# A fused attention, convolution and mLSTM kernel: other row counts in the last pair of heads, and six small edits

## The chip, the cores and the metric

The kernel runs on one core of a Trainium2 chip. The core has a matrix engine (TensorE, PE in the profile; PEld is its weight load), a vector engine (VectorE, DVE), an activation engine (ScalarE, ACT), GpSimd (POOL) and SyncE (SP), which here only issues transfers. They run side by side and are held together by semaphores. The metric is the time of one execution on the device in microseconds (us), lower is better.

## The reference

Two blocks one after the other, on 512 tokens of 1024 features. The first is an attention block with three kinds of attention of eight heads on one set of queries (compressed keys, selected keys, a window) and a sliding-window attention of eight more heads:

```python
mod = c @ w_ada[l] + b_ada[l]
shift, scale, gate = jnp.split(mod, 3, axis=-1)
h = rms_norm(x, g_pre[l]) * (1.0 + scale[:, None, :]) + shift[:, None, :]
proj = h @ w_in[l]
...
o_a = gts[0] * o_cmp + gts[1] * o_slc + gts[2] * o_win
y_a = (merge_heads(o_a) * jax.nn.silu(z_a)) @ w_o_nsa[l]
...
y_b = (merge_heads(o_b) * jax.nn.silu(z_b)) @ w_o_swa[l]
m_a, m_b = jnp.split(merge, 2, axis=-1)
y = (jax.nn.sigmoid(m_a) * y_a + jax.nn.sigmoid(m_b) * y_b) @ w_out[l]
x = x + gate[:, None, :] * rms_norm(y, g_post[l])
```

The compressed keys and values come from a small network over blocks of 32 tokens: `jax.nn.silu(flat @ w1) @ w2`. The second block puts 16 meta tokens ahead, then a gated short convolution and an mLSTM mixer, each on a normed input and added to the residual, and a last norm:

```python
for i in range(DEPTH_2):
    u = _rmsnorm(h, norm_w[i])
    if i % N_MIXERS == 0:
        h = h + _short_conv_mixer(u, conv_in_w[j], conv_w[j], conv_out_w[j])
    else:
        h = h + _mlstm_mixer(u, mlstm_in_w[j], mlstm_gate_b[j], mlstm_head_norm_w[j], mlstm_out_w[j])
h = _rmsnorm(h, final_norm_w)
```

## The kernel before

Everything lies transposed: features on the 128 partitions, tokens along the free dimension, so a [1024, 512] matrix is eight tiles `k` of 128 x 512. Each engine has a program of its own, written out by hand, and waits for the others by semaphores; no scheduler changes the order.

**Weights.** All large weights come as a stream of chunks of 128 x 2048, two buffers in turn. SyncE loads a chunk into `raw`; ScalarE copies it rounded into `w_hi` in two halves (`chunk_lands_and_splits`, line 404); GpSimd subtracts for `w_lo` in four pieces (`low_parts`, line 331), and the end of a chunk's pieces starts the load of the next but one. Every product is made of three matmuls, high by high, low by high, high by low (`group`, line 416). Such a group for one `k` and one tile is called a row here. TensorE waits with `rows_ready` for the piece of `w_lo` that a row needs.

**First stage.** TensorE projects chunk after chunk. For the compression network VectorE gathers the input in `cin` (`compression_input`, line 1434), ScalarE rounds it (`compression_input_high`, line 1056), VectorE fills a rest of the buffer with zeros (line 1440) and subtracts for the low part (line 1442), and TensorE's `compress` (line 636) starts when that is there.

**Attention.** The heads are handled in four pairs (`pair`), each in eight steps `s`: query block `s // 2`, head `s % 2`. In each step TensorE turns the probabilities (lines 747 to 753), makes the scores of the next step (line 715), and multiplies the turned probabilities with the values (lines 767 to 773). VectorE adds the position terms and takes the maxima of the next step (lines 1511 to 1520), ScalarE exponentiates (line 1090). So that TensorE has work meanwhile, rows of projections are put in between: slot 0 of a step ahead of the turning, slot 1 behind the scores of the next step and ahead of the values. `fill_schedule(tiles, rows_at)` deals them out: `rows_at[2 * s + slot]` is the number of rows. In the first three pairs 64 rows are dealt out, in the last pair 48, and 8 of them stand ahead of its first step in both kernels. ScalarE splits a new chunk at the steps in `SPLIT_AT`, and reads a finished tile out (`tile_out`) in the step and slot in which its last row stands.

**Output projections.** `wo_tile` makes 16 tiles of four rows, `w_out_tile` 8 tiles of eight rows. A tile lies in a bank of PSUM until VectorE (lines 1612 and 1617) or ScalarE (lines 1166 and 1167) has read it; `s_wo_out` and `s_out_out` count the reads. `wo_bank(k, x)` and `lin_outs` say which bank.

**Norm and residual.** With the last tiles the squares are added up (`norm_add_dve`), TensorE sums them over the partitions (line 454), ScalarE takes the root (line 468), VectorE inverts (line 475), TensorE spreads the result over all partitions (`norm_spread_pe`, line 483). The gate of the reference (`gate`) is summed on VectorE in four parts (`lane_sums`, lines 1350 and 1353), totalled by TensorE (line 831) and multiplied into `gpost`. Then VectorE runs a loop over `k`: product (line 1645), addition to the residual (line 1647), and the low part `low_u` for the next stage (line 1640), which needs ScalarE's high part (line 1173). The last norm of the kernel is made the same way; its spread runs twice, into two banks, one for ScalarE's copy (line 1321), which GpSimd uses for two of the eight output tiles, and one for VectorE (line 1919), which makes the other six.

## Time and profile before

| | |
|---|---|
| median of 3 runs | 1523.7 us (1522.71 to 1528.69) |
| the profiled execution | 1522.71 us, of it the span from first to last instruction 1521.0 us |
| PE busy in the span | 1481.1 us, 97% |
| DVE busy | 733.2 us, 48% |
| POOL busy | 600.1 us, 39% |
| ACT busy | 529.5 us, 35% |
| chain of work that ended last | PE 89%, DVE 5%, issue 2%, POOL 2%, ACT 1% |

The stages in the span: the first stage to about 104 us, the four pairs of heads from there to 398 us (the last one from 338.5 on), the output projections to 490, the residual and the first tiles of the convolution to 538, the convolution to 971, the mLSTM to 1495 and the end. Matmuls are pipelined: the trace draws one on 512 columns as 0.40 us long, and the next may start 0.23 us after it. So a stretch in which TensorE shows no idle time may still hold small delays, and the distances between starts say more than the durations.

### The profile page before, as it was taken

To read this page: it belongs to the slowest core of one execution; us is meant where nothing else is said; L and a number is where in the kernel's file an instruction comes from. 1 tells how busy PE (TensorE), PEld (TensorE's weight loads), DVE (VectorE), ACT (ScalarE), POOL (GpSimd) and SP (SyncE) were. 2 spreads that over 40 slices of the span, in tenths; PEclk is the share of its full clock that TensorE was granted. 3 is DMA by queue.
4 is the path that set the end of the run, shared out by engine and by line. 5 is a ranking of instruction groups with operands and counts; after the bars stand their busy time and mean duration, and the time that the engine had idled before them with its cause. 6 is when DMAs were issued, how large, how long until landed. Compare 5 with 4: busy or idle time off the path is not lost.

```text
span 1521.0 us, 24675 instructions
## 1 busy us (share of the span) xinstructions
PE 1481.1 (97%) x9414; PEld 1330.0 (87%) x9414; DVE 733.2 (48%) x1550; ACT 529.5 (35%) x947; POOL 600.1 (39%) x488
## 2 busy tenths in 40 slices
PE   5999999999999899999999999999999999999997
PEld 3778888888877899999999999998888889889886
DVE  6646666667667743324324221343623533352364
ACT  5544434443424432232232223333323322332333
POOL 5763132321354253353443444434333343433331
PEclk9999999999999999999999999999999999999998
DMA  9341111111344122322322222232222132212211
GB/s 375 112 138 56 56 57 53 61 49 56 111 154 151 56 88 83 107 83 83 110 83 83 90 92 95 83 98 66 83 88 90 62 110 83 89 63 83 84 56 56
DMA packets 23509, 139.76 MB, mean 92 GB/s; under 512 B 3353, under 2 KB 3353, under 8 KB 7586
## 3 DMA queue, kind: packets, MB, share of 16 engines
q1 hardware_dynamic: 18624, 128.46, 23.8%
q10 hardware_dynamic: 4834, 10.60, 2.1%
q8 instruction: 35, 0.57, 0.2%
q14 instruction: 16, 0.13, 0.0%
HBM read 136.93 MB, written 2.11 MB: 91 GB/s over the span
## 4 chain that ended last, share of the span: by engine, by line
PE 89%; DVE 5%; issue 2%; POOL 2%; ACT 1%; DMA 0%; DVEq 0%; POOLq 0%; ACTq 0%
PE lin L416 74%; PE aux L969 3%; PE aux L770 2%; PE aux L715 1%; PE aux L941 1%; PE aux L416 1%; POOL w_lo L331 1%; PE aux L773 1%; PE lin L715 1%; PE aux L747 1%; PE aux L483 1%; DMA residual<-x_t 0%; PE aux L950 0%; POOL x_lo L366 0%; PE aux L454 0%
## 5 line engine op out<-in xcount | busy, mean ns | idle before, releaser
L331 POOL TENSOR_TENSOR w_lo<-w_raw,w_hi 128x512 fp32r<-128x512 f32 x448 | 577.9, 1321 | 894.6 <-ACT w_hi L404 894.6
L416 PE MATMUL lin<-x_hi,w_hi 128*128 128x512 f32 (+2 forms) x2056 | 555.4, 324 | 12.0 <-DVE x_lo L1383 5.3
L416 PE MATMUL lin<-x_lo,w_hi 128*128 128x512 f32 (+2 forms) x2056 | 549.2, 322 | 0.0
L416 PE MATMUL lin<-x_hi,w_lo 128*128 128x512 f32 (+2 forms) x2056 | 548.9, 321 | 0.0
L416 PEld LDWEIGHTS lin<-x_hi,w_hi 128*128 128x128 f32 x2056 | 340.4, 189 | 44.3 <-issue 7.4
L416 PEld LDWEIGHTS lin<-x_hi,w_lo 128*128 128x128 f32 x2056 | 340.1, 189 | 29.7
L416 PEld LDWEIGHTS lin<-x_lo,w_hi 128*128 128x128 f32 x2056 | 339.3, 188 | 27.0 <-issue 1.0
L404 ACT ACTIVATE w_hi<-w_raw 128x1024 fp32r<-128x1024 f32 x224 | 223.9, 1049 | 116.3 <-PE lin L416 112.3
L1090 ACT ACTIVATE prob<-prob,neg_max 128x31 f32<-128x31 f32 (+6 forms) x128 | 60.2, 471 | 131.1 <-DVE neg_max L1520 131.1
L1665 DVE TENSOR_TENSOR conv_in<-conv_c_gate,lin 128x272 f32<-128x272 f32 (+1 forms) x30 | 11.6, 427 | 187.9 <-PE lin L416 187.9
L416 PE MATMUL lin<-mix,w_hi 128*128 128x512 f32 x256 | 80.6, 396 | 0.2 <-DVE mix L1865 0.2
L1191 ACT ACTIVATE squares<-conv_tanh 128x528 f32<-128x528 f32 x16 | 10.3, 645 | 159.1 <-DVE conv_tanh L1683 159.1
L416 PEld LDWEIGHTS lin<-mix,w_hi 128*128 128x128 f32 x256 | 48.0, 188 | 12.2 <-issue 0.6
L416 PE MATMUL lin<-conv_lo,w_hi 128*128 128x272 f32 (+1 forms) x256 | 52.1, 285 | 0.0
L416 PE MATMUL lin<-conv_hi,w_lo 128*128 128x272 f32 (+1 forms) x256 | 52.1, 285 | 0.0
L416 PE MATMUL lin<-conv_hi,w_hi 128*128 128x272 f32 (+1 forms) x256 | 52.1, 285 | 0.0
L416 PE MATMUL lin<-mix,w_lo 128*128 128x512 f32 x128 | 50.6, 395 | 0.0
L1907 DVE TENSOR_TENSOR residual<-residual,lin 128x512 f32<-128x512 f32 x32 | 22.0, 686 | 56.7 <-PE lin L416 56.6
L1801 DVE TENSOR_TENSOR qk_T<-u_rstd,lin 128x512 f32<-128x512 f32 x16 | 11.0, 688 | 67.0 <-PE lin L416 67.0
L1520 DVE TENSOR_REDUCE neg_max<-prob 128x1 f32<-128x31 f32 (+6 forms) x128 | 40.5, 378 | 1.1
L770 PE MATMUL aux<-values,prob_T 128*128 128x64 f32 x320 | 41.0, 275 | 0.0
L1799 DVE TENSOR_TENSOR v_T<-u_rstd,lin 128x272 f32<-128x272 f32 (+1 forms) x32 | 12.3, 426 | 59.2 <-PE lin L416 59.2
(346 smaller groups left out, 1878.7 us busy)
## 6 DMA issues: line engine op xcount, KB each, us to landing
w_raw<-wstream SPq DMA_DIRECT2D x112, 1024.0 KB, 4.7
ada_shift_scale<-w_ada SPq DMA_DIRECT2D x8, 1024.0 KB, 20.3
ada_gate<-w_ada_gate ACTq DMA_DIRECT2D x4, 1024.0 KB, 5.7
residual<-x_t ACTq DMA_DIRECT2D x1, 2048.0 KB, 9.1
out_t<-residual ACTq DMA_DIRECT2D x6, 256.0 KB, 2.9
residual<-x_t SPq DMA_DIRECT2D x1, 1280.0 KB, 7.4
neg_m<-row_store ACTq DMA_DIRECT2D x4, 256.0 KB, 3.2
e_m<-row_store ACTq DMA_DIRECT2D x4, 256.0 KB, 3.2
```

The costliest lines, as they stand in the source:

```text
L331: eng.tensor_tensor(wlo[h][:, cols], raw[h][:, cols], whi[h][:, cols].bitcast(F32), ALU.subtract).then_inc(s_lo, 1)
L404: a.activation(whi[h][:, cols], raw[h][:, cols], ACT.Copy).then_inc(s_hi, 1)
L416: ins = t.matmul(o, w[half][:, c0:c0 + P], x(k, t0, cnt), start=(n == 0), stop=(n == 3 * kts - 1))
L483: ins = t.matmul(aux[bank + b][:, o:o + ln], rcol[0:ln, j:j + 1].to_broadcast([ln, P]), ident[0:ln, 0:ln], start=True, stop=True)
L715: ins = eng.matmul(out, q_parts[:, x, e, qs], part, start=(part is high), stop=(part is low))
L747: eng.transpose(b[0][:, P * j:P * j + P], prob[:, P * j:P * j + P], ident[:])
L770: eng.matmul(o[:, DH * (x + 1):DH * (x + 2)], prob_T[:, 512 * x + P * j:512 * x + P * j + P], v_of(tile, j, e), start=(j == 0), stop=(j == i))
L773: ins = eng.matmul(o[:, 3 * DH:4 * DH], prob_T[:, 1152 + P * j:1152 + P * j + P], v_of(V_B, i - 1 + j, e), start=(j == js[0]), stop=(j == 1))
L969: ins = eng.matmul(h_bank(x)[:, t0:T1], v_part[0:ln, j, fs], a_part[0:ln, j, t0:T1], start=(j == 0 and p == 0), stop=(j == NST - 1 and p = ...
L1090: ins = act(probs[e][:, p0:p1], probs[e][:, p0:p1], ACT.Exp, bias=nmaxs[:, e, x:x + 1], accum_out=prob_ss[:, e, x:x + 1])
L1520: ins = eng.tensor_reduce(nmaxs[:, e, x:x + 1], prob[:, p0:p1], AX.X, ALU.max, negate=True)
L1907: tt(res[:, j, META:T2], res[:, j, META:T2], out_bank(j), ALU.add).then_inc(s_mlo_out, 1)
```

## The change

The row counts in the last pair of heads are other ones, with the same sum. Six small edits: `wo_bank` and the output tiles of `w_out_tile` use four banks in turn, and the waits count reads of the tile four before in place of two before; the total of the norm `n1` is made in two parts with the gate totals in between, and the gates are used in two halves (`post_gate`), the second one inside the residual loop ahead of k = 4; in that loop `low_u(k - 1)` stands ahead of the addition; `compression_input_high(0)` stands ahead of the split of the fourth chunk; the zero fill of line 1440 waits for the input and not for ScalarE; the last norm is spread once, and VectorE waits for ScalarE's copy of it.

```diff
         def wo_bank(k, x):
-            return aux[x] if k == 1 else lin[x][:, 0, :]
+            return aux[x] if k % 2 else lin[x][:, 0, :]
...
-        FILL = {False: fill_schedule(8, [8] + 14 * [4] + [0]), True: fill_schedule(6, [8] + 5 * [2] + 10 * [3])}
+        FILL = {False: fill_schedule(8, [8] + 14 * [4] + [0]), True: fill_schedule(6, [8] + 3 * [2, 4] + 4 * [2, 3] + [2])}
...
                         j = 4 * c + 2 * m + x
-                        if c > 1 or m:
-                            eng.wait_ge(s_wo_out, j - 1)
-                        else:
-                            eng.wait_ge(s_wo_out, x + 1)
+                        eng.wait_ge(s_wo_out, j - 3)
                         wo_tile(c, m, x).then_inc(s_chunk if m and x else s_wo, 1)
...
-                return group(eng, (j // 2) % 2, (j % 2) * P, 256, KD, lin_outs(j % 2, TB1),
+                return group(eng, (j // 2) % 2, (j % 2) * P, 256, KD, [(out_bank(j), TB1[0])],
...
-                eng.wait_ge(s_wo_out, 15 + j)
+                eng.wait_ge(s_wo_out, 13 + j)
...
-                eng.wait_ge(s_out_out, j - 1)
+                if j >= 4:
+                    eng.wait_ge(s_out_out, j - 3)
...
-            for c in range(N_GATE):
+            def gate_total(c):
                 eng.wait_ge(s_gate_sum, c + 1)
                 for j in range(2):
-                    ins = eng.matmul(aux[0][:, 2 * c + j:2 * c + j + 1], gate_acc[:, c, P * j:P * j + P], ones[:, 0:1],
+                    ins = eng.matmul(aux[c // 2][:, 2 * c + j:2 * c + j + 1], gate_acc[:, c, P * j:P * j + P], ones[:, 0:1],
                                      start=True, stop=True)
-            ins.then_inc(s_gate_tot, 1)
-            norm_total_pe(eng, n1, TB1, KD)
+                return ins
+
+            eng.wait_ge(n1.added, KD - 2)
+            total_columns(eng, ssum, TB1, lambda j: aux[2], last=False)
+            gate_total(0)
+            eng.wait_ge(n1.squared, KD)
+            total_columns(eng, sq[:, (KD - 1) % 2, :], TB1, lambda j: aux[2], first=False).then_inc(n1.total, 1)
+            gate_total(1).then_inc(s_gate_tot, 1)
             norm_spread_pe(eng, n1, TB1)
+            gate_total(2)
+            gate_total(3).then_inc(s_gate_tot, 1)
...
-            norm_spread_pe(eng, n4, TB1, bank=3)
             norm_spread_pe(eng, n4, TB1)
...
             chunk_lands_and_splits(eng, START["proj"] + 2)
+            compression_input_high(0)
             chunk_lands_and_splits(eng, START["proj"] + 3)
-            compression_input_high(0)
...
-                    act(sq[:, g, 0:T1], lin[g][:, 0, 0:T1], ACT.Square, scale=0.5).then_inc(n1.squared, 1)
-                    act(m_a[:, j, :], lin[g][:, 0, 0:T1], ACT.Copy, scale=0.5).then_inc(s_out_out, 1)
+                    act(sq[:, g, 0:T1], out_bank(j), ACT.Square, scale=0.5).then_inc(n1.squared, 1)
+                    act(m_a[:, j, :], out_bank(j), ACT.Copy, scale=0.5).then_inc(s_out_out, 1)
...
-            act(rstd[:, 0:T1], aux[3][:], ACT.Copy).then_inc(s_rstd, 1)
+            act(rstd[:, 0:T1], aux[2][:], ACT.Copy).then_inc(s_rstd, 1)
...
-                eng.wait_ge(s_cin_hi, src + 1)
+                eng.wait_ge(s_cin, src + 1)
                 own.up(ts(cin_parts[src][:, :, 0, 2 * NC:64], cin[:, :, 0, 0:64 - 2 * NC], 0.0, None, ALU.mult))
                 own.settle()
+                eng.wait_ge(s_cin_hi, src + 1)
...
                 for k in (2 * c, 2 * c + 1):
-                    norm_add_dve(eng, n1, k, T1, KD)
-            eng.wait_ge(s_gate_tot, 1)
-            own.up(tt(mod[:, 16:24], aux[0][:, 0:8], bada[:, 16:24], ALU.add))
-            own.settle()
-            own.up(tt(gpost[:], gpost[:], mod[:, 16:24], ALU.mult))
+                    if k < KD - 1:
+                        norm_add_dve(eng, n1, k, T1, KD)
+
+            def post_gate(half):
+
+                ks = slice(4 * half, 4 * half + 4)
+                eng.wait_ge(s_gate_tot, half + 1)
+                own.up(tt(mod[:, 16 + ks.start:16 + ks.stop], aux[half][:, ks], bada[:, 16 + ks.start:16 + ks.stop], ALU.add))
+                own.settle()
+                own.up(tt(gpost[:, ks], gpost[:, ks], mod[:, 16 + ks.start:16 + ks.stop], ALU.mult))
+                own.settle()
+
             norm_invert_dve(eng, n1, TB1)
+            post_gate(0)
...
+                if k == KD // 2:
+                    post_gate(1)
                 own.up(stt(aux[3][:], m_a[:, k, :], gpost[:, k:k + 1], aux[2][:], ALU.mult, ALU.mult))
+                if k:
+                    low_u(k - 1)
                 own.settle()
                 tt(res[:, k, META:T2], res[:, k, META:T2], aux[3][:], ALU.add).then_inc(s_x1, 1)
-                if k:
-                    low_u(k - 1)
...
-            eng.wait_ge(n4.spread, 2)
+            eng.wait_ge(n4.spread, 1)
+            eng.wait_ge(s_rstd, 2)
```

In the last pair the rows in slot 1 and in slot 0 of the next step are thus 2 and 2, 2 and 2, 2 and 3, 3 and 3 (four times) and 3 at the end before, and 2 and 4 (three times), 2 and 3 (four times) and 2 now.

TensorE's order in the last pair, at the turning of step 1 (lines 747 and 749), as the difference between the two kernels; `aux` and `lin` are PSUM banks, `x_hi`, `x_lo` the activations, `w_hi`, `w_lo` the weights:

```order
 L416 MATMUL lin<-x_hi,w_lo 128x512
+L416 MATMUL lin<-x_hi,w_hi 128x512
+L416 MATMUL lin<-x_lo,w_hi 128x512
+L416 MATMUL lin<-x_hi,w_lo 128x512
+L416 MATMUL lin<-x_hi,w_hi 128x512
+L416 MATMUL lin<-x_lo,w_hi 128x512
+L416 MATMUL lin<-x_hi,w_lo 128x512
 L747 MATMUL aux<-ident,prob 128x128
 L749 MATMUL lin<-ident,prob 128x128
```

Two rows more stand ahead of the turning; at step 2 it is the same, and one more ahead of that of step 3. TensorE's order in a late step, behind the scores and ahead of the product with the values (lines 767 and 770):

```order
 L416 MATMUL lin<-x_lo,w_hi 128x512
 L416 MATMUL lin<-x_hi,w_lo 128x512
-L416 MATMUL lin<-x_hi,w_hi 128x512
-L416 MATMUL lin<-x_lo,w_hi 128x512
-L416 MATMUL lin<-x_hi,w_lo 128x512
 L767 MATMUL aux<-vc_tok,prob_T 128x64
 L770 MATMUL aux<-values,prob_T 128x64 x6
```

One row is gone there, and likewise in the steps around it. ScalarE's order in the first stage, before:

```order
L404 ACTIVATE w_hi<-w_raw 128x1024 [waits chunk_done,raw_full1]
L404 ACTIVATE w_hi<-w_raw 128x1024
L1056 ACTIVATE cmp_in_hi_lo<-cmp_in 128x16x62 [waits cmp_in]
L1051 ACTIVATE keys_hi_twice<-aux 64x512 [waits proj_tile]
L1051 ACTIVATE keys_hi_twice<-aux 64x512 x3
```

and now (the lines of the changed kernel have other numbers):

```order
L1061 ACTIVATE cmp_in_hi_lo<-cmp_in 128x16x62 [waits cmp_in]
L404 ACTIVATE w_hi<-w_raw 128x1024 [waits chunk_done,raw_full1]
L404 ACTIVATE w_hi<-w_raw 128x1024
L1056 ACTIVATE keys_hi_twice<-aux 64x512 [waits proj_tile]
L1056 ACTIVATE keys_hi_twice<-aux 64x512 x3
```

The rounding of the compression input has moved ahead of the split of a chunk.

## Rows read from the trace of the kernel before

**Rows 1.** The page's busy time, share of the span and instructions of each engine.
```profile
PE 1481.1 (97%) x9414; PEld 1330.0 (87%) x9414; DVE 733.2 (48%) x1550; ACT 529.5 (35%) x947; POOL 600.1 (39%) x488
```
**Rows 2.** What TensorE waited for in the whole span: us, times, longest.
```profile
PE aux L747 <- ACT prob L1090: 1.4, 2, 1.0
...
PE lin L416 <- DVE tmp L1612: 0.6, 1, 0.6
PE lin L416 <- ACT merge_a L1167: 0.5, 1, 0.5
```
**Rows 3.** First stage, in order of time: start, length, instruction, idle time before.
```profile
48.76 3.07 DVE L1434 TENSOR_TENSOR cmp_in<-lin,small_inputs 64x248 f32<-64x248 f32 x8 [7.50 <-PE lin L416]
...
50.66 10.97 POOL L331 TENSOR_TENSOR w_lo<-w_raw,w_hi 128x512 fp32r<-128x512 f32 x8 [5.32 <-ACT w_hi L404]
52.32 2.01 ACT L404 ACTIVATE w_hi<-w_raw 128x1024 fp32r<-128x1024 f32 x2 [0.79 <-PE aux L416]
54.23 1.02 ACT L1056 ACTIVATE cmp_in_hi_lo<-cmp_in 128x992 fp32r<-128x992 f32 x1
...
55.79 2.20 DVE L1442 TENSOR_TENSOR cmp_in_hi_lo<-cmp_in,cmp_in_hi_lo 128x992 fp32r<-128x992 f32 x1
...
58.04 0.38 PE L636 MATMUL aux<-w_hi,cmp_in_hi_lo 128*126 128x256 f32 x1 [2.14 <-DVE cmp_in_hi_lo L1442]
```
**Rows 4.** Last pair: turnings, exponentials, GpSimd's pieces; line 1552's min/median/max; idle weight loads.
```profile
350.95 0.44 PE L747 MATMUL aux<-ident,prob 128*128 128x128 f32 x2 [1.02 <-ACT prob L1090]
...
357.91 0.38 PE L747 MATMUL aux<-ident,prob 128*128 128x128 f32 x2
...
358.74 5.01 POOL L331 TENSOR_TENSOR w_lo<-w_raw,w_hi 128x512 fp32r<-128x512 f32 x4 [15.07 <-ACT w_hi L404]
...
365.21 0.19 ACT L1090 ACTIVATION_READ_ACCUMULATOR prob<-prob,neg_max 128x1 f32 x1
...
365.60 0.49 PE L747 MATMUL aux<-ident,prob 128*128 128x128 f32 x3
...
374.10 0.49 PE L747 MATMUL aux<-ident,prob 128*128 128x128 f32 x3
...
382.83 0.66 PE L747 MATMUL aux<-ident,prob 128*128 128x128 f32 x4
...
392.42 0.66 PE L747 MATMUL aux<-ident,prob 128*128 128x128 f32 x4
...
L1552 DVE TENSOR_TENSOR coef<-coef,gates_pair x8: 162/164/1152, 340.0 to 395.2; 128x3 f32<-128x3 f32 x8
...
PEld aux L747 <- ACT prob L1090: 3.1, 4, 1.5
```
**Rows 5.** The chain that ended last, one piece: start, length, line and count.
```profile
416.08 38.59 PE lin L416 x165
```
**Rows 6.** The norm and the residual loop, in order of time.
```profile
490.83 1.28 ACT L468 ACT_TABLE_LOAD   x1
...
492.30 0.27 ACT L468 ACTIVATE rstd_columns<-aux,eps 128x4 f32<-128x4 f32 x1 [0.19 <-PE aux L454]
...
503.31 0.76 DVE L1640 SCALAR_TENSOR_TENSOR x_lo<-residual,small_inputs,x_hi 128x528 fp32r<-128x528 f32 x1
503.43 0.74 ACT L1173 ACTIVATE x_hi<-residual,small_inputs 128x528 fp32r<-128x528 f32 x1 [0.81 <-DVE residual L1647]
...
504.77 0.69 DVE L1647 TENSOR_TENSOR residual<-residual,aux 128x512 f32<-128x512 f32 x1
```
**Rows 7.** The end, in order of time; then output transfers from 1512 us, 40 slices.
```profile
1510.47 3.04 PE L483 MATMUL aux<-ident,rstd_columns 128*128 128x128 f32 x16 [0.74 <-DVE rstd_columns L475]
1511.84 0.60 ACT L1321 ACTIVATE rstd<-aux 128x512 f32<-128x512 f32 x1 [0.42 <-PE aux L483]
...
1513.55 4.04 DVE L1919 SCALAR_TENSOR_TENSOR residual<-residual,small_inputs,aux 128x512 f32<-128x512 f32 x6 [3.14 <-PE aux L483]
...
GB/s 0 0 0 0 0 0 0 0 0 0 0 64 382 364 401 346 373 392 392 410 419 410 364 392 410 373 373 382 391 373 382 382 401 392 410 319 27 0 0 0
```

## The prediction

> **What bounds the kernel now.** I read the page first: TensorE (PE) is busy for 97% of the span [rows 1]. So a change can only pay where TensorE stands still, and the second view is the list of what TensorE waited for. It holds few entries, and three of them lie at places that this change touches: 1.4 us for the exponentials (line 1090), 0.6 us for line 1612 and 0.5 us for line 1167 [rows 2]. A fourth is the wait for the subtraction of line 1442 early on, 2.14 us [rows 3]. In the last pair of heads the weight loads of the turnings stood idle four times, 3.1 us in all [rows 4]. Then come the timelines of these five places and of the end of the kernel. All sums are made against the profiled execution: its time is 1522.7 us, and its span 1521.0; the median of the runs, 1523.7, is 1.0 us above it.
>
> **Part A, the compression input (two of the six small changes).** TensorE starts the compression at 58.04 after 2.14 us of idle time, because VectorE's subtraction (55.79, 2.20 us) waits for ScalarE's high part (54.23, 1.02 us), and that one stands behind the split of the next weight chunk (52.32, 2.01 us), though its input was done at 48.76 + 3.07 = 51.83 [rows 3]. After the change ScalarE begins the high part at 51.87 and ends it at 52.9; the zero fill of line 1440 is then done before, beside it. The subtraction runs from 52.9 and ends by 55.1, ahead of the end of TensorE's gate matmuls (58.04 - 2.14 = 55.90), so the stall goes. Its size is 2.14 us and the 0.17 that the trace hides of each stall, since a matmul is drawn 0.40 us long where the next could start after 0.23: 2.3 us. What is late next: the low parts of the next chunk on GpSimd. The moved split ends 0.6 later, at 54.9, but GpSimd is busy with the chunk before until 50.66 + 4 x 1.25 = 55.7, so that costs nothing. But the subtraction and GpSimd's pieces do not run beside each other: eight pieces took 10.97 us where four take 5.01 elsewhere [rows 3, 4], so one of them was stretched by about 1 us, and the subtraction took 2.20. With the subtraction now among the first four pieces, the first piece of the next chunk ends near 58.2 (50.66, five pieces and 1.3 us in which it is held) instead of 56.9, and TensorE, which would want it at 57.7, waits 0.5. Behind this, the next projection's first piece follows a split that waits for TensorE itself, so it moves along. I take 2.0 us gained; the ends are 1.7 (that wait in full and a little more) and 2.4 (none of it).
>
> The Trainium skill, "SBUF — State Buffer", section "Who interferes with whom", says that a VectorE instruction with two SBUF inputs and a GpSimd instruction that reads SBUF exclude each other, the later one blocked until the first ends. The trace agrees (2.20 us for the subtraction, 1 us too much in the eight pieces); without this rule part A would be 2.3 us, with it 1.8 to 2.0.
>
> **Part B, the last pair of heads (the named change).** Eight steps; in each TensorE turns the probabilities (line 747), makes the scores of the next step, does some rows of projections (slot 1), multiplies with the values and does more rows (slot 0 of the next step). One row is three matmuls at 38.59 / 165 = 0.234 us, 0.70 us [rows 5]. Beside this runs a chain that no row can shorten: turning, scores, VectorE's maxima, ScalarE's exponentials, next turning. Where the chain is longer than TensorE's work, TensorE stalls. Before, it stalls ahead of step 2 by 1.19 us (350.95: 1.02 of idle time and the hidden 0.17) and ahead of step 1 by 0.51 (the other of the two entries, 0.34, and 0.17) [rows 2, 4]. Of the four idle weight loads two more are left; a load may idle 0.27 us before TensorE loses anything (1.5 at most, where 1.19 was lost), so the four are 3.1 - 4 x 0.27 = 2.0 us of stall, and 0.33 falls to steps 6 and 7, about half each. Between two turnings lie 4, 4, 5, 6, 6, 6, 6 rows before, and 6, 6, 6, 5, 5, 5, 5 after. The early steps get two rows more, 1.4 us each: both early stalls go, a gain of 1.7. The late steps lose one row, 0.70 us each, and that is a cover taken away. The turnings start at 357.91, 365.60, 374.10, 382.83 and 392.42, so the late steps took 7.69, 8.50, 8.73 and 9.59 us. The chain of the first was ready at 365.21 + 0.19, 7.5 us after its start; the last two steps were bound by it, and for the second I take 7.8, between them, since it works on longer rows than the first and shorter ones than the third. TensorE's work with five rows is 6.99, 7.80, 7.85 and 8.74. The new stalls are 0.55, 0.05, 0.88 and 0.85, 2.3 us, plus 0.05 in the last step, where two rows just cover the copies. So the pair loses 2.35, gets back 1.7 and 0.33 (the old late stalls are contained in the new ones): 0.3 us slower. One more term: GpSimd's four pieces from 358.74 [rows 4] start 1.0 us after the exponentials of step 3 end; after the change that is 0.6 us later against the turning, and VectorE's small product of line 1552, which takes 0.16 us as a rule and 1.15 at most [rows 4], will fall into a piece that is half done. That is the nearest price, about 0.6 us, on the chain of a step that is now bound by it: 1.0 us slower for part B. The ends: 2.0 us faster, if the late chain is shorter than I read it, and 1.6 slower, if line 1552 pays its full 1.15.
>
> The same rule of the skill is behind the 0.6: line 1552 has two SBUF inputs. Without it part B would be 0.3 us slower.
>
> **Part C, four banks in turn for both output projections.** Before, a tile waits until the tile two before it was read out. That cost 0.6 us of idle time once on line 1612 and 0.5 once on line 1167 [rows 2]; the modelled length of a matmul hides 0.17 of each, and the first matmul behind a stall is 0.11 slower. That is 0.83 and 0.75, 1.6 us. After the change the reads waited for are those of the tile four before, at least 2.8 us earlier (a tile of four rows). Later work follows TensorE, so the gain stays. Ends: 0.8 (one of the two replaced by another wait) and 1.7.
>
> **Part D, the norm ahead of the convolution stage.** The totals of the norm are made earlier, beside the gates. But ScalarE's root waits for its table load too, 490.83 + 1.28 = 492.11, and it started at 492.30 [rows 6]: 0.17 us gained. In the residual loop VectorE's low part now stands ahead of the addition. The low part of k = 3, which released TensorE at 504.07 (503.31 + 0.76) [rows 6], comes 0.5 earlier by the order, but the second half of the gates (two tiny products and their waits, 0.4 us, an estimate from the 0.16 us of line 1552 and the signals between) now stands ahead of it. Behind that TensorE needs for a tile 18 matmuls on 528 columns, about 2.2 us, and VectorE 0.69 + 0.76 + 0.76 less small overlaps: no stall, with no margin. I take 0.15 gained, between 0.5 gained and 0.4 lost.
>
> **Part E, the end.** One spread instead of two: the second half of the 3.04 us of line 483 goes, VectorE starts when ScalarE's copy ends (1511.84 + 0.60) instead of at 1513.55 [rows 7], 1.0 us earlier. But the output transfers run at 350 to 410 GB/s from the first to the last slice [rows 7], and GpSimd's first tile, behind the same copy (1512.44 + 1.28 for its multiplication), doesn't come earlier. Only the start moves, from that tile to VectorE's first, near 1513.2. I take 0.55, between 0.4 and 1.0.
>
> **The sum.** -2.0 + 1.0 - 1.6 - 0.15 - 0.55 = -3.3 us. From the profiled time that is 1519.4, from the median 1520.4; I say 1519.9. The bounds of the terms together reach from 7.6 gained to 0.5 gained, but they will not all fall on one side.
>
> **The rivals.** First, the late chain of the pair shrinks with the rows, since VectorE is free of the outputs earlier: part B gains its 2.0 us instead of losing 1.0, which gives 1516.9. Against it: in steps 3 to 6 VectorE sat idle before its first copy, so it is not what shortens. Chance 15%. Second, the gain of part A is swallowed at a later fixed point, such as the landing of a weight chunk: 1521.9. Against it: each transfer there is started by GpSimd's last piece of a chunk, which moves forward too, by less (0.6 us). 12%. Third, slower than before: in the residual loop the low part of tile k-1, now ahead of the addition of tile k, must wait for ScalarE's high part (0.74 us) each time [rows 6]. If the product ahead of it (as long as the low part) does not run beside ScalarE, a pass takes 0.69 + 0.74 + 0.76 + 0.76 and the signals, 3.0 us instead of 2.1; above 2.2 us per tile TensorE waits: 3 times 0.9 and 5 times 0.8, 6.7 us, which gives 1526.6. Against it: the product needs only VectorE's own addition. 4%. Fourth, the change does not do what it says: the rows pulled ahead wait for weights. Against it: the pieces from 358.74 on are the third chunk's, done 5.01 us later, and its first row is wanted two steps after that [rows 4]. Then 1521.5, 2%.
>
> **How the numbers follow.** The forecast, 1519.9, has 67%. Its own range is about 1517.5 to 1522.3. With the rivals the range is 1516.4 to 1523.2. What a measurement of this kernel can tell from no change is about 0.5%, 7.6 us: faster than 1516.1 needs the first rival and the good ends of the other parts, 5%; slower than 1531.3 needs the third and more, 2%; 93% lie between.
>
> **What would show each step right or wrong.** A: the first compression matmul starts by 55.9, and the projection behind it by 58.4. B: no wait ahead of steps 1 and 2 of the last pair, and waits of 0.5 to 1.2 us ahead of steps 4, 6 and 7; if those late waits are absent, B was wrong. C: the waits on lines 1612 and 1167 are gone and nothing stands in their place. D: the low part of k = 3 at most 0.6 us closer to the end of the output projection; a pass of the loop of 2.17 us. E: VectorE starts 0.1 us after ScalarE's copy, and the end comes 0.4 to 1.0 earlier behind it.

## The result, and the profile after

| | before | changed |
|---|---|---|
| median of 22 executions | 1527.4 us (1522.7 to 1531.5) | 1522.8 us (1522.0 to 1525.7) |
| ratio, 95% interval | | 0.998 (0.9972 to 0.9987) |
| the traced execution, span | 1521.0 us | 1520.2 us |

By the ratio the change makes the kernel faster by 0.2%, 3.0 us (2.0 to 4.3); the two medians are 4.5 us apart, and the two traces 0.7 us. The forecast was a gain of 3.3 us, so the size agrees; but the sum that gave it does not hold term by term. The time that was forecast, 1519.9 us, was 2.9 us too low, and the measured 1522.8 lies outside the forecast's own range of 1517.5 to 1522.3: the forecast started from 1523.2 (1519.9 and the 3.3), taken from three executions of the kernel before that lay at the low end of what it does, 4.2 us below its median here. Several numbers for one change are what the experiments had to explain.

Of the busy times, which stood in [rows 1] before, nothing can be read:

```profile
PE 1481.7 (97%) x9414; PEld 1331.5 (88%) x9414; DVE 734.4 (48%) x1551; ACT 529.4 (35%) x947; POOL 601.6 (40%) x488
```

What TensorE waited for in the changed kernel (us in total, times, longest) answers to [rows 2]: the waits on the two output projections are gone, the one on the exponentials has grown from 1.4 to 2.2, and two short ones on `w_lo` stand where one did.

```profile
PE lin L416 <- DVE x_lo L1654: 3.3, 2, 2.8
...
PE aux L747 <- ACT prob L1095: 2.2, 3, 0.9
...
PE lin L416 <- POOL w_lo L331: 0.7, 2, 0.4
```

**First stage** (timeline of the changed kernel: start, length, instruction, idle time before), against [rows 3]:

```profile
48.81 3.06 DVE L1439 TENSOR_TENSOR cmp_in<-lin,small_inputs 64x248 f32<-64x248 f32 x8 [7.49 <-PE lin L416]
...
51.90 1.04 ACT L1061 ACTIVATE cmp_in_hi_lo<-cmp_in 128x992 fp32r<-128x992 f32 x1 [0.33 <-DVE cmp_in L1439]
...
53.05 1.26 DVE L1448 TENSOR_TENSOR cmp_in_hi_lo<-cmp_in,cmp_in_hi_lo 128x992 fp32r<-128x992 f32 x1 [0.96 <-ACT cmp_in_hi_lo L1061]
...
50.70 11.02 POOL L331 TENSOR_TENSOR w_lo<-w_raw,w_hi 128x512 fp32r<-128x512 f32 x8 [5.32 <-ACT w_hi L404]
...
55.78 0.28 PE L636 MATMUL aux<-w_hi,cmp_in_hi_lo 128*126 128x256 f32 x1
```

The rounding starts at 51.90, the subtraction ends at 54.3, and the compression starts at 55.78 with no idle time. The eight pieces of GpSimd still take 11 us: only the subtraction is shorter (1.26 us for 2.20).

**Last pair**, against [rows 4]:

```profile
350.21 0.38 PE L747 MATMUL aux<-ident,prob 128*128 128x128 f32 x2
...
357.81 0.38 PE L747 MATMUL aux<-ident,prob 128*128 128x128 f32 x2
...
365.82 0.55 PE L747 MATMUL aux<-ident,prob 128*128 128x128 f32 x3 [0.88 <-ACT prob L1095]
...
382.53 0.66 PE L747 MATMUL aux<-ident,prob 128*128 128x128 f32 x4 [0.71 <-ACT prob L1095]
...
392.13 0.66 PE L747 MATMUL aux<-ident,prob 128*128 128x128 f32 x4 [0.66 <-ACT prob L1095]
...
359.84 0.66 DVE L1558 TENSOR_TENSOR coef<-coef,gates_pair 128x3 f32<-128x3 f32 x1
...
357.95 5.01 POOL L331 TENSOR_TENSOR w_lo<-w_raw,w_hi 128x512 fp32r<-128x512 f32 x4 [16.02 <-ACT w_hi L404]
```

The waits ahead of steps 1 and 2 are gone. Those ahead of 4, 6 and 7 are there, and line 1558 (1552 before) is held in one of GpSimd's pieces: 0.66 us for its usual 0.16.

**The norm and the residual loop**, against [rows 6]:

```profile
490.35 2.08 PE L483 MATMUL aux<-ident,rstd_columns 128*128 128x128 f32 x8 [0.40 <-DVE rstd_columns L475]
491.10 4.96 POOL L331 TENSOR_TENSOR w_lo<-w_raw,w_hi 128x512 fp32r<-128x512 f32 x4 [7.17 <-ACT w_hi L404]
...
492.52 0.76 DVE L1661 SCALAR_TENSOR_TENSOR aux<-merge_a,small_inputs,aux 128x512 f32<-128x512 f32 x1 [1.99 <-PE aux L483]
...
494.80 1.82 DVE L1654 SCALAR_TENSOR_TENSOR x_lo<-residual,small_inputs,x_hi 128x528 fp32r<-128x528 f32 x1
...
496.68 0.81 PE L416 MATMUL lin<-x_hi,w_hi 128*128 128x272 f32 x2 [2.75 <-DVE x_lo L1654]
```

Two things are new. The spread of the norm takes 2.08 us, where it took 1.16 before. And the first low part takes 1.82 us, where such an instruction takes 0.77: it was issued while GpSimd had its last piece to do (491.10 + 4.96 = 496.06) and ended 0.56 us behind it. The stretches of the same time (busy us of each engine, then PEclk, DMA share, GB/s) show the cause of the first: TensorE ran at half its clock, 1.2 in place of 2.4 GHz, from 490.1 on, when it had done nothing but one-column sums for 2.7 us and had then stood idle for 0.1 of the 0.4 us ahead of the spread. In the trace of before the clock fell at 494.1, when the spread was done.

```profile
486.00:490.00 4.00, 3.95 (x30) 3.59 (x29) 0.00 (x0) 2.56 (x5) 0.00 (x0) 1.00 0.52 215
490.00:494.00 4.00, 3.58 (x16) 3.49 (x16) 1.83 (x5) 1.97 (x3) 2.90 (x3) 0.51 0.00 0
```

**Lengths of stretches** are the measure from here on, since the clock leaves most of them alone; each is the distance between the starts of two of TensorE's instructions in a trace: (a) the first sum of the first norm to the projection behind the compression, (b) first turning of the last pair to the first matmul of the output projections, (c) from there to the last one, (d) from there to the first of the convolution, (e) from there to the first one on the third output tile, which stands behind the two rows of k = 3 and 0.73 us ahead of those of k = 4 (the texts on record call it the first on tile k = 4), (f) from the totals of that stage's norm to the spread of the next, (g) the spread of the last norm to the end of the span. The last column tells how long TensorE ran at half clock near the norm of (d). Ten of the seventeen traces are shown.

| trace | a | b | c | d | e | f | g | half clock |
|---|---|---|---|---|---|---|---|---|
| before | 46.68 | 59.60 | 91.16 | 8.63 | 7.76 | 456.4 | 10.51 | 6.8 |
| changed | 44.77 | 60.62 | 89.60 | 9.69 | 8.35 | 456.4 | 10.22 | 10.2 |
| before again | 46.65 | 59.60 | 91.16 | 9.85 | 7.82 | 456.4 | 10.05 | 10.2 |
| changed again | 44.75 | 60.59 | 89.61 | 8.45 | 8.39 | 456.4 | 10.75 | 6.8 |
| rows alone | 47.27 | 60.61 | 91.16 | 8.68 | 8.58 | 458.7 | 11.22 | 10.2 |
| rows undone | 44.73 | 59.60 | 89.57 | 8.46 | 8.38 | 458.7 | 9.83 | 6.8 |
| norm undone | 44.76 | 60.62 | 89.60 | 10.00 | 7.76 | 458.7 | 9.85 | 10.2 |
| banks alone | 46.68 | 59.63 | 89.60 | 9.85 | 7.79 | 458.8 | 10.29 | 10.2 |
| input alone | 44.74 | 59.65 | 91.15 | 8.63 | 7.75 | 458.7 | 10.33 | 6.8 |
| other rows | 44.77 | 58.72 | 89.59 | 8.45 | 8.61 | 458.7 | 10.77 | 10.2 |

The columns b and c repeat to 0.05 us where nothing that bears on them was edited. Column d has two values 1.2 us apart for one and the same kernel, by when the clock falls, and f has two values 2.3 us apart that go with no edit.

### The profile page after: what moved, and what is told of

The parts are those of the page before. It is cut to its first block, busy times and chain, and to the rows that moved or that the text cites. A ratio compares the mean times of both kernels' runs of the same rounds, so it can differ in the third digit from the quotient of the medians.

```text
span 1520.2 us, 24678 instructions
## 1 busy us (share of the span) xinstructions
PE 1481.7 (97%) x9414; PEld 1331.5 (88%) x9414; DVE 734.4 (48%) x1551; ACT 529.4 (35%) x947; POOL 601.6 (40%) x488
## 4 chain that ended last, share of the span: by engine, by line
PE 89%; DVE 5%; POOL 2%; issue 2%; ACT 2%; DMA 0%; DVEq 0%; POOLq 0%; ACTq 0%
PE lin L416 73%; PE aux L975 3%; PE aux L416 2%; PE aux L770 2%; PE aux L715 1%; PE aux L947 1%; POOL w_lo L331 1%; PE lin L715 1%; PE aux L773 1%; PE aux L747 1%; PE aux L483 1%; DMA residual<-x_t 0%; PE aux L956 0%; ACT prob L1095 0%; POOL x_lo L366 0%
## 5 line engine op out<-in xcount | busy, mean ns | idle before, releaser
L416 PE MATMUL lin<-x_hi,w_hi 128*128 128x272 f32 (+1 forms) x2032 | 546.1, 324 | 11.2 <-DVE x_lo L1388 5.6
L416 PE MATMUL lin<-x_lo,w_hi 128*128 128x272 f32 (+1 forms) x2032 | 539.8, 321 | 0.0
L416 PE MATMUL lin<-x_hi,w_lo 128*128 128x272 f32 (+1 forms) x2032 | 539.2, 320 | 0.0
L416 PEld LDWEIGHTS lin<-x_hi,w_hi 128*128 128x128 f32 x2032 | 335.9, 189 | 41.9 <-issue 7.4
L416 PEld LDWEIGHTS lin<-x_hi,w_lo 128*128 128x128 f32 x2032 | 335.7, 189 | 28.7
L416 PEld LDWEIGHTS lin<-x_lo,w_hi 128*128 128x128 f32 x2032 | 335.0, 188 | 26.0 <-issue 1.0
```

Source lines behind the costliest of these rows:

```text
L416: ins = t.matmul(o, w[half][:, c0:c0 + P], x(k, t0, cnt), start=(n == 0), stop=(n == 3 * kts - 1))
```

## The experiments

The times of whole executions (mean and median of 12 each, 34 of the changed kernel from two sets of runs, 146 of the kernel before from the five sets taken with the experiments; ratio of each to the kernel before on the same chip):

| kernel | mean | median | ratio (95% interval) |
|---|---|---|---|
| before | 1527.3 | 1527.7 | 1.0013 (1.0001 to 1.0025) |
| changed | 1523.5 | 1522.9 | 0.998 (0.9972 to 0.9987) and 0.9981 (0.9967 to 0.9995) |
| rows alone | 1528.5 | 1528.9 | 1.0011 (0.9996 to 1.0025) |
| input alone | 1525.9 | 1525.9 | 0.9991 (0.9978 to 1.0005) |
| banks alone | 1524.9 | 1524.6 | 0.998 (0.9964 to 0.9996) |
| norm alone | 1527.2 | 1526.8 | 0.9999 (0.9985 to 1.0014) |
| end alone | 1525.1 | 1525.2 | 0.9984 (0.9969 to 0.9999) |
| rows undone | 1522.2 | 1521.9 | 0.9972 (0.9958 to 0.9986) |
| input undone | 1526.0 | 1526.3 | 0.9989 (0.9978 to 1.0001) |
| norm undone | 1523.8 | 1523.8 | 0.9984 (0.9972 to 0.9996) |
| gates first | 1523.4 | 1522.7 | 0.9978 (0.9965 to 0.999) |
| low part behind | 1522.9 | 1522.5 | 0.9974 (0.9958 to 0.9989) |
| other rows | 1522.0 | 1522.2 | 0.9968 (0.9955 to 0.998) |
| other rows, norm undone | 1522.2 | 1522.7 | 0.9971 (0.996 to 0.9982) |
| other rows, low part behind | 1521.1 | 1521.0 | 0.9959 (0.9945 to 0.9973) |

A mean of 12 is uncertain by about 0.5 us, and the kernel before came out at 1.0013 against itself, with an interval that leaves 1 out, so a difference of 2 us in these columns can be none; the stretches tell smaller ones. The kernel before was also slower on the chip of the last three experiments (banks alone, end alone, and other rows with the low part behind: its mean there is 1528.2, on the other three 1526.5 to 1527.3).

### The kernel before and the changed one, once more

> The kernel before, once more, to learn how much of the measured 3.0 us is the spread of the kernel before itself: its runs lie between 1522.7 and 1531.5, those of the changed kernel between 1522.0 and 1525.7, while the two traces differ by only 0.73 us. Theory: the traces show the whole effect of the change (0.7 us) and the rest of the difference of the medians comes from executions in which the kernel before meets a delay that its trace does not hold; then a second trace of it, if it is a longer one, shows the extra microseconds in one or two places, most of all where the change also has an edit. Rival: the longer executions are evenly slower (a slightly lower clock), and no single place stands out. Ratio to the kernel before 0.999 to 1.001 by both.

> The changed kernel once more, for a second trace of it. Theory: the stages that hold no half clock repeat to 0.1 us (42.4 us to the compression, 60.6 for the last pair, 89.6 for the output projections, 0.0 to 0.1 us apart from the first trace), and what differs between executions is the stretches at half clock (at the norm, the end and between convolution and mLSTM) and the pace of the convolution, 456.4 or 458.7 us. Rival: other stages vary too, so that the comparison of single stretches says little. Ratio 0.997 to 0.999.

The second trace of the kernel before is 1.1 us longer than its first (span 1522.1), and the excess lies in the norm: the clock fell at 493.4, 0.2 us behind the start of the spread (d is 8.63 in one trace, 9.85 in the other). The delays do stand in single places, as the theory had it, but neither trace shows the 5 us between this kernel's lowest execution (1522.4) and its median, and the ratio, 1.0013, lies outside the forecast. The changed kernel's second trace repeats a, b and c to 0.03 us, as forecast, and has the short d: 8.45 us for 9.69. It pays elsewhere, with 3.4 us at half clock from 976.6 on, where the convolution passes into the mLSTM: from that spread to the one of the last norm it takes 535.4 us for 533.7. Seven of the seventeen traces have this second fall, and it costs 1.6 to 1.7 us in each. So the comparison of two traces, 0.7 us, was one draw out of many, and the difference of d in it, 1.06 us, no effect of the change.

### The row counts

```diff
-        FILL = {False: fill_schedule(8, [8] + 14 * [4] + [0]), True: fill_schedule(6, [8] + 5 * [2] + 10 * [3])}
+        FILL = {False: fill_schedule(8, [8] + 14 * [4] + [0]), True: fill_schedule(6, [8] + 3 * [2, 4] + 4 * [2, 3] + [2])}
```

> The kernel before with the new row counts alone. Theory: the late steps of the last pair are bound by the chain of maxima and exponentials, so TensorE waits about 1.0, 0.9 and 0.8 us ahead of steps 4, 6 and 7 (the first with 0.5 us for line 1552 held by a GpSimd piece), and the two early waits (0.5 and 1.2 us) are gone: the last pair is 1.0 us longer than before (0.7 to 1.3), ratio about 1.0007. Rival: the late waits come from something else in the changed kernel (its shifted first stage), then they are not there and the pair is 1.5 to 2 us shorter, ratio about 0.999.

On the kernel before, this line alone brings the waits ahead of steps 4, 6 and 7 (turnings, as above, and the waits):

```profile
361.28 0.38 PE L747 MATMUL aux<-ident,prob 128*128 128x128 f32 x2
...
369.28 0.55 PE L747 MATMUL aux<-ident,prob 128*128 128x128 f32 x3 [0.87 <-ACT prob L1090]
...
PE aux L747 <- ACT prob L1090: 2.2, 3, 0.9
```

The pair takes 60.61 us for 59.60. The rival, that the late waits come from the changed first stage, is out.

> The changed kernel with the row counts of before. Theory: the row counts cost 1.0 us wherever they stand, so from the first turning of the last pair to the output projection this kernel takes 59.6 us (changed kernel 60.6), with waits ahead of steps 1 and 2 instead of 4, 6 and 7; median about 1.0 us below the changed kernel's. Rival: the changed kernel's other edits shorten the same waits, and the counts are worth nothing there (within 0.3 us of 60.6).

Taken back in the changed kernel, the same line gives 59.60 again, and the mean falls by 1.3 us. The new row counts cost 1.0 us with the other edits and without them.

If each step takes the longer of TensorE's work and a chain that no row shortens, the table can be made better: six rows where the chain is long (steps 4, 6, 7 and 2), four or five where TensorE has more to do than the chain.

```diff
-        FILL = {False: fill_schedule(8, [8] + 14 * [4] + [0]), True: fill_schedule(6, [8] + 3 * [2, 4] + 4 * [2, 3] + [2])}
+        FILL = {False: fill_schedule(8, [8] + 14 * [4] + [0]), True: fill_schedule(6, [8] + [2, 2, 2, 4, 2, 3, 3, 3, 2, 3, 3, 3, 3, 3, 2])}
```

> The changed kernel with other row counts in the last pair: between the turnings 4, 6, 5, 6, 5, 6, 6 and 2 at the end. Theory (each step takes the longer of TensorE's work and a chain that no row shortens): waits of 0.5 us ahead of step 1, 0.0 to 0.3 ahead of step 4, 0.2 and 0.15 ahead of steps 6 and 7, 0.2 at the end, so 58.5 us for the pair (58.3 to 58.9), 1.1 us less than the kernel before and 2.1 less than the changed one. Rival: the chains grow again where rows are put (through VectorE's or GpSimd's work beside them), and the pair stays above 59.3.

```profile
342.71 0.33 PE L747 MATMUL aux<-ident,prob 128*128 128x128 f32 x1 [0.35 <-ACT prob L1095]
349.21 0.38 PE L747 MATMUL aux<-ident,prob 128*128 128x128 f32 x2
356.12 0.38 PE L747 MATMUL aux<-ident,prob 128*128 128x128 f32 x2
363.81 0.49 PE L747 MATMUL aux<-ident,prob 128*128 128x128 f32 x3
...
PE aux L747 <- ACT prob L1095: 0.4, 1, 0.4
```

One wait is left, ahead of step 1, and the pair takes 58.72 us, 0.9 less than before and 1.9 less than changed (58.5 was forecast). The model of the chain is good enough to make the table from it.

### The compression input

```diff
-            chunk_lands_and_splits(eng, START["proj"] + 3)
             compression_input_high(0)
+            chunk_lands_and_splits(eng, START["proj"] + 3)
...
-                eng.wait_ge(s_cin_hi, src + 1)
+                eng.wait_ge(s_cin, src + 1)
...
+                eng.wait_ge(s_cin_hi, src + 1)
```

> The kernel before with the two edits of the compression input alone. Theory: the stall of 2.1 us ahead of the compression costs more than its length in some executions, since TensorE's clock falls to half behind it (one trace of the kernel before with the new row counts shows 3.4 us at half clock from 59.4 on, and 1.6 us lost there). So the first stage is 1.8 us shorter in every execution, and the runs with the lowest mean clock (0.988 to 0.990, seen only in kernels that have that stall) are gone: median 2.5 to 3.5 us below the kernel before's, ratio 0.9977 to 0.9985. Rival: the fall comes from the norms alone; then the median is 1.8 us lower and runs with a mean clock of 0.989 or less remain.

> The changed kernel with the order of the compression input as before. Theory: the first stage is 1.8 us longer (44.7 us to the compression, 1.9 to the next projection), the clock falls behind the stall in some executions, and runs with a mean clock of 0.989 or less come back, as in the kernel before; median 2 to 3.5 us above the changed kernel's, 1525 to 1526.3. Rival: 1.8 us longer and nothing else, and the lowest mean clock stays at 0.991.

Stretch a is 44.74 us with the edit alone and 44.77 in the changed kernel, 46.68 without: 1.9 us, of which 0.1 goes in the stretch behind. The rest of the theory was that the stall costs more in some executions, through the clock. It does in two of the seven traces that have the stall. In the one with the input edit undone stretch a is 48.20 us, and the way from there to the last pair, with a second fall of the clock at 116, 1.4 us longer than in the changed kernel. In the one of the rows alone the clock fell behind it, and the projection came 0.6 us later for that, and the start of the last pair another 0.9 (stretches of that kernel; columns as above):

```profile
56.00:59.00 3.00, 0.85 (x8) 0.81 (x8) 2.96 (x3) 2.95 (x4) 3.00 (x2) 1.00 0.64 191
59.00:63.00 4.00, 4.00 (x18) 3.52 (x17) 3.88 (x6) 0.00 (x0) 2.76 (x3) 0.57 0.38 131
```

But the test that was named went against the theory: with the edit alone there still were executions with a mean clock of 0.990 and 0.989, and with it undone the lowest was 0.992. One of the changed kernel's own 22 had 0.990 too. The median with the edit alone fell by 1.8 us, as the rival had it; with it undone the median rose by 3.4, as the theory had it. The means give 1.4 and 2.5 us, which 1.8 fits as well.

### The four banks

```diff
-            return aux[x] if k == 1 else lin[x][:, 0, :]
+            return aux[x] if k % 2 else lin[x][:, 0, :]
...
-                eng.wait_ge(s_out_out, j - 1)
+                if j >= 4:
+                    eng.wait_ge(s_out_out, j - 3)
```

> The kernel before with the four banks in turn alone, both output projections. Theory: the two waits of the output projections are gone, the stage takes 89.6 us instead of 91.16, and the mean of the executions falls by the same 1.6 us (1 to 2.2), ratio 0.9985 to 0.9994. Rival: what the clock costs elsewhere changes with it (the norm then starts 1.6 us earlier), and the mean falls by 2.5 us or more, or by less than 0.5.

Column c: 89.60 us for 91.16, alone as in the changed kernel, and 89.57 to 89.61 in every trace with the edit. The mean is 2.4 us below the kernel before's, with an uncertainty of 0.8, and by the ratio on the same chip 3.1 us (0.6 to 5.5), so the times do not exclude the rival.

### The norm and the residual loop

> The changed kernel with its whole edit of the norm and the residual loop taken back (totals, gate halves, order in the loop). Theory: these edits cost 1.8 us (a spread at half the clock, the first low part held by a GpSimd piece, longer passes), so this kernel is 1.8 us faster than the changed one (1.4 to 2.1) in the stretch from the last matmul of the output projection to the first on tile k = 4 of the convolution. Rival: the loss is a matter of when the stretch starts against GpSimd's pieces and the weight loads, not of the order in it; then it stays within 0.5 us of the changed kernel's.

The theory, read from one pair of traces, fell, and the rival held: this stretch is 17.8 us long (d and e) where the changed kernel's is 18.0. The spread of the old order ran at half clock too:

```profile
490.73 2.07 PE L483 MATMUL aux<-ident,rstd_columns 128*128 128x128 f32 x8 [0.57 <-DVE rstd_columns L475]
497.05 0.81 PE L416 MATMUL lin<-x_hi,w_hi 128*128 128x272 f32 x2 [4.25 <-DVE x_lo L1638]
```

so the 0.9 us by which the changed kernel's spread was longer (2.08 for 1.16) was the clock's draw in that execution and not the order's doing. What the order does is seen between traces with the same 6.8 us at half clock: before, 8.63 + 7.76 = 16.39; rows undone, 8.46 + 8.38 = 16.84; and the totals behind it come 14.85 instead of 14.71 us later. That is 0.6 us of cost. The two traces with 10.2 us (before again, changed) give the same 0.6. Two rows of the kernel before, and then the trace with the row counts undone, show where:

```profile
494.03 0.76 DVE L1645 SCALAR_TENSOR_TENSOR aux<-merge_a,small_inputs,aux 128x512 f32<-128x512 f32 x1 [1.25 <-PE aux L483]
...
496.94 0.93 DVE L1640 SCALAR_TENSOR_TENSOR x_lo<-residual,small_inputs,x_hi 128x528 fp32r<-128x528 f32 x1
```

```profile
492.81 1.52 DVE L1654 SCALAR_TENSOR_TENSOR x_lo<-residual,small_inputs,x_hi 128x528 fp32r<-128x528 f32 x1
...
495.73 0.77 DVE L1654 SCALAR_TENSOR_TENSOR x_lo<-residual,small_inputs,x_hi 128x528 fp32r<-128x528 f32 x1
...
497.90 0.77 DVE L1654 SCALAR_TENSOR_TENSOR x_lo<-residual,small_inputs,x_hi 128x528 fp32r<-128x528 f32 x1
...
499.30 0.16 DVE L1642 TENSOR_TENSOR mod<-aux,small_inputs 128x4 f32<-128x4 f32 x1
499.49 0.16 DVE L1644 TENSOR_TENSOR small_inputs<-small_inputs,mod 128x4 f32<-128x4 f32 x1
...
500.36 0.76 DVE L1654 SCALAR_TENSOR_TENSOR x_lo<-residual,small_inputs,x_hi 128x528 fp32r<-128x528 f32 x1
...
490.03 5.43 POOL L331 TENSOR_TENSOR w_lo<-w_raw,w_hi 128x512 fp32r<-128x512 f32 x4 [7.17 <-ACT w_hi L404]
```

The first low part is issued 2.28 us behind the first product (490.53 in this trace) instead of 2.91, but it is held by GpSimd for 0.75 us, and ends 3.80 us behind the product instead of 3.84. A pass then takes 2.17 us for 2.07, and the second half of the gates stands between the addition of k = 3 and its low part: it holds the next product up by 0.39 us and makes the third pass of the low parts 2.45 us long. So the low part of k = 3 ends 6.74 us behind the first matmul of the convolution, before 6.15. The Trainium skill, "SBUF — State Buffer", "Who interferes with whom", has the rule for the 1.52: a VectorE instruction with two SBUF inputs and a GpSimd instruction reading SBUF exclude each other. The traces agree. Of the seventeen, the first low part met pieces of GpSimd's in sixteen; in fifteen it took 0.93 to 1.86 us, and in one 0.76 while the piece beside it took 1.79 instead of 1.27. In the only trace in which it came after the last piece (gates first, below) both have their usual length, 0.77 and 1.27.

```diff
+            gate_total(2)
+            gate_total(3).then_inc(s_gate_tot, 1)
             norm_spread_pe(eng, n1, TB1)
-            gate_total(2)
-            gate_total(3).then_inc(s_gate_tot, 1)
```

> The changed kernel with the third and fourth gate totals ahead of the spread, so that TensorE does not stand idle between the total of the norm and the spread. Theory: TensorE fell to half its clock in that idle stretch, so now the spread's eight matmuls run at the full clock and take 1.2 us where they took 2.1; the spread starts at most 0.3 us later, and the first matmul of the convolution comes 0.5 to 0.9 us earlier relative to the last one of the output projection. Rival: the clock falls some time after the last wide matmul whatever small ones follow; then the spread runs at half the clock again and starts later by up to 0.6 us, and the convolution starts 0 to 0.6 us later.

The rival was right: TensorE's clock fell at 489.5 in spite of the small matmuls, and the spread started 1.5 us later, where 0.6 was the most expected, since the gate totals themselves ran at half clock:

```profile
489.41 2.66 PE L829 MATMUL aux<-ones,ada_gate_sums 128*128 128x1 f32 x12
...
491.93 2.05 PE L483 MATMUL aux<-ident,rstd_columns 128*128 128x128 f32 x8
```

```diff
                 own.up(stt(aux[3][:], m_a[:, k, :], gpost[:, k:k + 1], aux[2][:], ALU.mult, ALU.mult))
-                if k:
-                    low_u(k - 1)
                 own.settle()
                 tt(res[:, k, META:T2], res[:, k, META:T2], aux[3][:], ALU.add).then_inc(s_x1, 1)
+                if k:
+                    low_u(k - 1)
```

> The changed kernel with the low part behind the addition in the residual loop, as before; the totals and the gate halves stay. Theory: a pass takes 2.07 us instead of 2.17, so from the first matmul of the convolution to the first on tile k = 4 it is 8.0 us where the changed kernel took 8.35; the first low part is issued 0.7 us later, but GpSimd's fourth piece, which holds it in the changed kernel (1.82 us instead of 0.76), is nearly over by then, so the first matmul comes within 0.3 us of the changed kernel's. Rival: the low part is held for a whole piece there too, and the convolution starts 1 us later.

Passes take 2.07 us again, and e is 8.18 us for 8.35 (8.0 was expected), with another 0.2 gained behind it. The first matmul of the convolution came 0.02 us from the changed kernel's (d 9.71 for 9.69), but not by the theory's way: the low part was held for a piece there too (1.86 us), as the rival had it, and only because the spread was 0.65 us shorter in this execution (1.43 for 2.08, the clock fell within it) did the two cancel.

> The kernel before with the edits of the norm and the residual loop alone. In the traces of the kernel before and its like the stretch from the last matmul of the output projection to the totals of the next norm took 31.1, 32.4 and 31.9 us, 32.9 in the changed one and 32.5 in the changed one without these edits. Theory one: the edits cost 0.4 to 1 us there and give nothing else, median 0.4 to 1 us above the kernel before's. Theory two: they cost the same there, but fewer executions run the convolution at the slower of its two paces (458.7 us instead of 456.4), so the median is 1 us or more below the kernel before's although the stretch is longer; ratio 0.999 or less.

Mean 1527.2, median 1526.8: no difference to the kernel before that these columns can tell. It bears out neither theory: the median is 0.9 us below the kernel before's, neither above it nor 1 us or more below, and its own trace has the slow pace of the convolution.

### The end

```diff
-            norm_spread_pe(eng, n4, TB1, bank=3)
             norm_spread_pe(eng, n4, TB1)
...
-            act(rstd[:, 0:T1], aux[3][:], ACT.Copy).then_inc(s_rstd, 1)
+            act(rstd[:, 0:T1], aux[2][:], ACT.Copy).then_inc(s_rstd, 1)
...
-            eng.wait_ge(n4.spread, 2)
+            eng.wait_ge(n4.spread, 1)
+            eng.wait_ge(s_rstd, 2)
```

> The kernel before with the single spread of the last norm alone. Theory, from the traces: from the start of that spread to the end of the kernel 9.8 us at the full clock where the double spread takes 10.05, and 10.8 at half the clock where it takes 11.2: a gain of 0.2 to 0.45 us. Rival (the prediction's): 0.55 us or more. By the times of whole executions the two can't be told apart; the trace decides.

The trace of this kernel, and under it the second one of the kernel before, both at the full clock:

```profile
1512.78 1.16 PE L483 MATMUL aux<-ident,rstd_columns 128*128 128x128 f32 x8 [0.74 <-DVE rstd_columns L475]
1513.97 0.60 ACT L1320 ACTIVATE rstd<-aux 128x512 f32<-128x512 f32 x1 [0.24 <-PE aux L483]
1514.65 2.49 POOL L394 TENSOR_TENSOR residual<-residual,rstd 128x512 f32<-128x512 f32 x2 [18.33 <-ACT rstd L1320]
1514.68 4.04 DVE L1919 SCALAR_TENSOR_TENSOR residual<-residual,small_inputs,aux 128x512 f32<-128x512 f32 x6 [1.96 <-ACT rstd L1320]
```

```profile
1512.08 2.05 PE L483 MATMUL aux<-ident,rstd_columns 128*128 128x128 f32 x16 [0.74 <-DVE rstd_columns L475]
1513.28 0.60 ACT L1321 ACTIVATE rstd<-aux 128x512 f32<-128x512 f32 x1 [0.25 <-PE aux L483]
...
1514.17 4.04 DVE L1919 SCALAR_TENSOR_TENSOR residual<-residual,small_inputs,aux 128x512 f32<-128x512 f32 x6 [2.15 <-PE aux L483]
```

VectorE starts 1.90 us behind the start of the spread instead of 2.09, and the end comes 9.83 instead of 10.05 us behind it: 0.2 us. At half clock it is 10.77 for 11.22. In [rows 7] the clock had fallen in the middle of the spread (1511.3), so that its second half took 1.9 us (1511.60 to 1513.51), where it takes 1.05 at the full clock in the second trace. The mean of this kernel is 2.2 us below the kernel before's, of which the trace explains 0.2.

### Two combinations

> Everything of the change but two things: the row counts are the other ones (4, 6, 5, 6, 5, 6, 6 and 2), and the norm and the residual loop are as before. Theory: the counts are worth 1.9 us against the changed kernel, and the old order of the norm and loop 0.6 us at the same clock, since the third pass isn't lengthened by the gates' second half (0.4) and three passes are 0.1 shorter. So 58.7 us for the pair, 7.8 from the first matmul of the convolution to tile k = 4, and a median of 1520.5 (1519.5 to 1522), 7 us below the kernel before's. Rival: the edits of the norm cost nothing in the median of many executions (the changed kernel without them had a median 0.9 us above the changed one's); then this one is no better than the kernel with the other counts alone, 1522.2.

> The changed kernel with the other row counts (4, 6, 5, 6, 5, 6, 6 and 2) and with the low part behind the addition in the residual loop; the norm's totals and the gate halves stay as changed. Theory: 58.7 us for the pair, about 0.3 us less in the loop than the changed kernel, and the higher mean clock of all kernels with the changed totals (0.9937 against 0.9930): mean 1521.5, median 1521 to 1522.3, the lowest of all. Rival: the mean clock has nothing to do with the totals; then it is within the spread of the other two with these counts, means 1522.0 and 1522.2.

The first has the shortest single execution of all, 1518.06 us, and its trace shows the forecast stretches (58.73 for the pair, 7.78 for e, 6.8 us at half clock, the fast pace of the convolution; span 1516.3, 4.7 below the kernel before's under the same conditions). But its median is 1522.7, where 1520.5 was forecast and 1522 was the upper end: the rival held, that it is no better than the other row counts in the changed kernel (1522.2). The second, which has these counts and moves the low part back, has the lowest mean and median of all, 1521.1 and 1521.0: by the ratio 6.3 us below the kernel before (4.1 to 8.4), against 3.0 for the change. Its mean clock, 0.9938, is what the theory had, but a mean that is uncertain by 0.5 us does not tell 1521.5 from 1522.0.

## Why the prediction was right and wrong

**Part A** (2.0 us gained, 1.7 to 2.4): 1.9 in the stretch, 1.8 with what follows. Right, with its next late thing: the projection behind the compression starts at 58.12 after 0.4 us of waiting for a piece of `w_lo` (0.5 forecast), and it was forecast by 58.4.

**Part B** (1.0 us lost): 1.0. The stalls were forecast as 0.55 and 0.6 for line 1552 ahead of step 4, 0.05, 0.88 and 0.85; they came as 1.04, 0, 0.87 and 0.82 (each gap between starts less the 0.23 of a matmul), 0.2 less in all, and the last step lost 0.24 where 0.05 was forecast, so that two small misses cancel. Line 1558 was held for 0.5 us of the 0.6. The first rival, a late chain that shrinks with the rows, is out: from the turning of step 6 to that of step 7 it takes 9.60 us with five rows and took 9.59 with six.

**Part C** (1.6 gained): 1.56, and 1.54 to 1.59 in every trace.

**Part D** (0.15 gained, from 0.5 gained to 0.4 lost): 0.6 lost at the same clock, outside the bounds. The step that failed is the one on the low part of k = 3, "comes 0.5 earlier by the order". The order only helps if the first low part of the loop comes earlier, and that one ran into one of GpSimd's pieces in either order. Then three passes of 2.17 us are 0.3 late, which the prediction itself gave as the length of a pass and did not add up, and the gates' second half adds 0.28 to the third. The third rival had this place, with a wait for ScalarE that isn't there. The root's 0.17 us came as forecast (8.46 for 8.63).

**Part E** (0.55 gained, 0.4 to 1.0): 0.2 at the full clock, 0.45 at half. This term was mis-sized. VectorE does start 0.1 us behind ScalarE's copy, but that is 0.2 us earlier at the full clock and not 1.0: the second half of the 3.04 us of line 483 and VectorE's late start were read from [rows 7], where the clock had fallen in the middle of the spread.

**The sum** of the measured stretches at the same clock is -1.85 + 1.0 - 1.55 + 0.6 - 0.2 = -2.0 us, not -3.3. The executions say 3.0 (2.0 to 4.3) by the ratio and 3.8 by the means of all runs. So the agreement of 3.3 and 3.0 is luck: the terms came 1.3 us short, and something that no term held made up for 1.0 of it. The other half of the error in the time was the base: the clock was in no term, though it moves the norm alone by 1.2 us between executions of one kernel; and the median of three executions, 1523.7, was taken for the kernel's, which is 1527.7 over 146. The chances were given as if 0.5% were needed to tell a difference, and 0.2% was told.

**What stays open** is the rest of 1 to 1.8 us. The clock has a share in it. Of the 146 executions of the kernel before, 36 had a mean granted clock of 0.990 or less and took 1527.9 to 1533.0 us; of the changed kernel's 34 it was one, of the 96 of the eight kernels built on the changed one none, and of the 60 of the five kernels with one part alone seven. Without these executions the means of the two kernels are 1526.3 and 1523.5, 2.8 us apart instead of 3.8. But the mean clock is not all. At 0.995 the kernel before has 15 executions between 1522.4 and 1523.9 us and 12 between 1526.1 and 1526.4, and the rounding of that figure can hide 1.5 us at most (0.001 of 1525 us); the changed kernel's 12 at 0.995 lie between 1522.5 and 1523.0. The traces offer the two paces of the convolution (2.3 us) for such a step, but which execution had which pace is not on record. That the changed totals of the norm bring the higher clock was the candidate: the kernels that have them had a mean clock of 0.9932 to 0.9938, those with the old ones 0.9925 to 0.9932. The end alone, with the old ones and 0.9938, speaks against it, and so does the norm alone, which is no faster. What decides when the clock falls has not been settled, nor why the convolution has two paces.

## What to carry to other kernels

Where a step takes the longer of the matrix engine's work and a chain beside it, write down both lengths per step from one trace and deal the filling out to the steps whose chain is longer; moving it to the early steps here cost 1.0 us, and the table made from the lengths gained 0.9. Compare two traces by stretches between fixed instructions, and take a second trace of each before believing a difference that stands where the granted clock changed. An instruction moved ahead gained nothing here, since another engine's work held up the first one of its kind. And the median of three executions was 4 us from that of 146, more than the change was worth.
